# A decoder trunk on 8 cores: a 21st home for weights, smaller output chunks, another queue for two kinds of loads, fewer unread products

**Profile.** The page is one execution under the profiler, slowest core; times in us unless marked ns, Lnnn a source line. Parts: engine busy times, 40 slices in busy tenths (PEclk is TensorE's granted clock), DMA queues, the critical chain, the costliest instruction groups (busy, mean ns, idle before and its releaser), DMA issues.

```text
span 605.4 us, 11645 instructions; the slowest of 8 cores (599.0 to 605.4 us)
## 1 busy us (share of the span) xinstructions
PE 576.4 (95%) x5311; PEld 300.4 (50%) x5311; DVE 115.4 (19%) x275; ACT 91.0 (15%) x206; POOL 38.9 (6%) x72
## 2 busy tenths in 40 slices
PE   4999999999999999999999999999998979979995
PEld 1334334353333433345524956365796334835694
DVE  0000000000005112412311103211104158131112
ACT  1211001011000112120100101100101146401010
POOL 1300010000001300001200001200002100020000
PEclk9999999999999999999999999999999979989998
DMA  8999989999644476799999999999999999999991
GB/s 227 340 347 350 294 212 344 338 345 339 238 154 123 155 227 224 216 300 317 342 344 343 345 337 318 333 347 344 345 338 327 332 345 347 340 333 300 334 336 19
DMA packets 29601, 179.21 MB, mean 296 GB/s; under 512 B 6768, under 2 KB 7152, under 8 KB 8176
## 3 DMA queue, kind: packets, MB, share of 16 engines
q1 hardware_dynamic: 29408, 178.41, 88.1%
q10 hardware_dynamic: 144, 0.05, 0.0%
HBM read 178.19 MB, written 0.26 MB: 295 GB/s over the span
## 4 chain that ended last, share of the span: by engine, by line
PE 90%; DMA 6%; DVE 2%; issue 1%; ACT 1%; SPq 0%
PE bank L1139 25%; PE bank L1022 18%; PE bank L1189 17%; PE bank L1041 10%; PE bank L1007 9%; DMA dw_taps<-params 5%; PE bank L1248 4%; PE bank L1125 3%; DMA ring<-weights 1%; PE bank L1370 1%; PE bank L1259 1%; PE bank L1229 0%; PE bank L1057 0%; DVE add_x L823 0%; DVE x_fm L825 0%
## 5 line engine op out<-in xcount | busy, mean ns | idle before, releaser
L1139 PE MATMUL bank<-ring,xs 128*32 128x512 f32 (+3 forms) x1984 | 177.7, 514 | 9.4 <-issue 3.2
L1139 PEld LDWEIGHTS bank<-ring,xs 128*32 128x32 f32 x1984 | 91.8, 110 | 86.5 <-issue 73.4
L1022 PE MATMUL bank<-ring,xs 128*128 128x512 f32 x240 | 111.8, 615 | 7.9 <-DMA ring<-weights 7.9
L1022 PEld LDWEIGHTS bank<-ring,xs 128*128 128x128 f32 x240 | 44.9, 195 | 68.2 <-issue 63.7
L1189 PE MATMUL bank<-ring,h_fm 128*32 128x256 f32 x1408 | 77.7, 379 | 0.0
L1189 PEld LDWEIGHTS bank<-ring,h_fm 128*32 128x32 f32 x1408 | 65.7, 110 | 10.8
L1041 PE MATMUL bank<-ring,h_fm 128*64 128x512 f32 (+1 forms) x176 | 59.8, 602 | 0.0
L1007 PE MATMUL bank<-ring,xs 128*64 128x512 f32 (+1 forms) x256 | 54.8, 571 | 0.0
L1041 PEld LDWEIGHTS bank<-ring,h_fm 128*64 128x64 f32 (+1 forms) x176 | 21.6, 163 | 36.0 <-issue 36.0
L1007 PEld LDWEIGHTS bank<-ring,xs 128*64 128x64 f32 x256 | 17.1, 136 | 35.5 <-issue 34.6
L720 DVE SCALAR_TENSOR_TENSOR h<-bank,pre_inv,gate 128x256 f32<-128x256 f32 (+1 forms) x27 | 12.5, 464 | 115.5 <-ACT gate L606 115.5
(11 more groups left out here) (139 smaller groups left out, 285.0 us busy)
## 6 DMA issues: line engine op xcount, KB each, us to landing
ring<-weights SPq DMA_DIRECT2D x167, 1024.0 KB, 22.3
ring<-weights SPq DMA_DIRECT2D x4, 256.0 KB, 7.9
x_fm<-x_in SPq DMA_DIRECT2D x2, 192.0 KB, 4.3
x_fm<-x_in SPq DMA_DIRECT2D x1, 384.0 KB, 11.5
mix_a<-spatial SPq DMA_DIRECT2D x1, 384.0 KB, 25.4
sgu_gain<-sgu_gain_shift SPq DMA_DIRECT2D x4, 64.0 KB, 3.7
sgu_shift<-sgu_gain_shift SPq DMA_DIRECT2D x4, 64.0 KB, 17.7
out<-x_fm SPq DMA_DIRECT2D x2, 128.0 KB, 2.5
```

Source lines behind the costliest of these rows:

```text
L1022: ins = pe.matmul(sums(phase, unit)[:], xs[:, k, A_TOKENS], raw(piece)[:, j * WIDE:(j + 1) * WIDE], start=(k == 0), stop=(k == KT - 1))
L1139: ins = pe.matmul(to, xs[:, k, tokens(band)], rhs, start=(k == 0 and first == 0), stop=(k == KT - 1 and first + many == len(steps)))
```

**Timings so far.**

| | us |
|---|---|
| median of 3 runs | 607.97 (607.09 to 634.64) |
| the profiled execution | 607.21 |
| its span, slowest core (2) | 605.4 |
| spans of the 8 cores | 599.0 to 605.4 |
| TensorE (PE) busy | 576.4 (95%) |
| VectorE (DVE) busy | 115.4 (19%) |
| ScalarE (ACT) busy | 91.0 (15%) |
| GpSimd (POOL) busy | 38.9 (6%) |
| moved by DMA | 179.21 MB, mean 296 GB/s |

**Task.**

```python
for i in range(2):
    x = x + 0.5 * rms_norm(swiglu(rms_norm(x, g[0]), ...), g[1])   # D_FF 2816
    m = sgu_mixer(rms_norm(x, g[2])) if i == 0 else conv_mixer(rms_norm(x, g[2]))
    x = x + rms_norm(m, g[3])
    x = x + 0.5 * rms_norm(swiglu(rms_norm(x, g[4]), ...), g[5])

def sgu_mixer(h):            # chunks of 128 positions, 8 groups of 256
    u, v = split(gelu(h @ w_in))                       # 2048 each
    v = layer_norm(v)
    mixed = einsum('gts,bcsgd->bctgd', tril(w_spatial), chunks(v)) + bias
    return (u * mixed) @ w_out
def conv_mixer(h):
    a, gate = split(h @ w_pw1)                         # 1024 each
    y = depthwise_causal_conv(a * sigmoid(gate), 31 taps) + b_dw
    return silu(layer_norm(y)) @ w_pw2
```

**Modification.**

- The ring has 21 homes from piece 60 on, and 20 before. The 21st home lies in room that the first sub-layer used. For this, the 64 earliest tokens of x (side B) get tiles of their own, `x_b` and `xs_b`, and the work tiles of later sub-layers move.
- The output products of sub-layers 1, 2 and 3 run in chunks (2, 2, 4), (1, 2, 2, 2, 4) and (1, 2, 2, 2, 4) in place of (4, 4), (3, 4, 4) and (3, 4, 4).
- The product for u runs in two pairs of steps, each with both halves of the depth, and twice as many products of 256 columns in place of 512.
- Slabs 0 and 2 of the first piece and pieces 1, 3 and 5 are issued by ScalarE; the loads of x are split into sides A and B.
- The table of taps is issued by ScalarE after sub-layer 3's output.
- The unread products go from 7, 3, 5, 9 to 4, 1, 2, 4.

```diff
-        ("sgu", [((0, 1), PAIR), ((2, 3), PAIR), ((4, 5, 6, 7), M)], M, (4, 4), 2, 3),
-        ("ffn", [(n, M) for n in FFN_SUPERS], M, (3, 4, 4), 4, 5),
-        ("ffn", [(n, M) for n in FFN_SUPERS], M, (3, 4, 4), 6, 7),
+        ("sgu", [((0, 1), PAIR), ((2, 3), PAIR), ((4, 5, 6, 7), M)], M, (2, 2, 4), 2, 3),
+        ("ffn", [(n, M) for n in FFN_SUPERS], M, (1, 2, 2, 2, 4), 4, 5),
+        ("ffn", [(n, M) for n in FFN_SUPERS], M, (1, 2, 2, 2, 4), 6, 7),
...
+U_PAIRS = ((4, 5), (6, 7))
 for q, sub in enumerate(SUBS):
-    PIECES += [("in", q, s, half) for steps, _ in sub[SUPERS] for half in range(2) for s in steps]
+    for steps, _ in sub[SUPERS]:
+        PIECES += [("in", q, s, half) for part in (U_PAIRS if (q, steps[0]) == (1, 4) else (steps,)) for half in range(2) for s in part]
...
-RING = 20
-X_REST_AFTER = 1
+RING = 21
+
+FEWER, FROM_ALL = RING - 1, 60
+
+ISSUED_BY_ACT = (1, 3, 5)
+X_REST_BEFORE = 2
...
+def slot_of(n):
+    return n % FEWER if n < FROM_ALL else (n - FROM_ALL + FEWER) % RING
...
             load_x(0)
-            load_slab(0)
+            load_slab(sp, 1)
             load_x(1)
-            for j in range(1, SLABS):
-                load_slab(j)
+            load_slab(sp, 3)
             for n in range(1, len(PIECES)):
-                if n >= RING:
-                    sp.wait_ge(*used.at(PIECES[n - RING]))
-                sp.dma_start(w_raw[n % RING], weights[weight_row(PIECES[n])]).then_inc(raw_loaded[n % RING], 16)
-                if n == X_REST_AFTER:
+                if n in ISSUED_BY_ACT:
+                    continue
+                if n == FROM_ALL:
+
+                    sp.wait_ge(*used.at(("in", 1, 3, 1)))
+                    sp.wait_ge(*x_step.at((0, "B", "xs")))
+                elif n >= FEWER:
+                    sp.wait_ge(*used.at(PIECES[before_in_slot(n)]))
+                if n == X_REST_BEFORE:
                     load_x(2)
+                sp.dma_start(w_raw[SLOT[n]], weights[weight_row(PIECES[n])]).then_inc(raw_loaded[SLOT[n]], 16)
...
-                if n == PLACE["in", 5, 0, 0]:
-                    sp.wait_ge(*used.at(("out", 3, N_OUT[3] - 1)))
-                    sp.dma_start(dw_taps[:], params[:, O_DW:]).then_inc(par_loaded, 16)
...
         @block.scalar
         def _(act):
             act.dma_start(par[:, 0:O_DW_B], params[:, 0:O_DW_B]).then_inc(gains_loaded, 16)
+            load_slab(act, 0)
+            load_slab(act, 2)
+            for n in ISSUED_BY_ACT:
+                act.dma_start(w_raw[n], weights[weight_row(PIECES[n])]).then_inc(raw_loaded[n], 16)
             act.preload_act_table(ACT.Sqrt)
...
+                if q == 3:
+                    act.wait_ge(*used.at(("out", 3, N_OUT[3] - 1)))
+                    act.dma_start(dw_taps[:], params[:, O_DW:]).then_inc(taps_loaded, 16)
...
+            def u_chunk(part, half):
+
+                steps = U_PAIRS[part]
+                for band in M:
+                    if (part, half) == (0, 0):
+                        wait_sums(("in", 1, 2), band)
+                    for j in range(SLABS):
+                        k = SLABS * half + j
+                        for g in range(STRIPS):
+                            piece = ("in", 1, steps[g // 2], half)
+                            if band == M[0] and j == 0 and g % 2 == 0:
+                                pe.wait_ge(*loaded(piece))
+                            at = j * WIDE + (g % 2) * GD
+                            ins = pe.matmul(sums(("in", 1, 2), band)[strip(g), part * GD:(part + 1) * GD], xs[:, k, tokens(band)],
+                                            raw(piece)[:, at:at + GD], start=(k == 0), stop=(k == KT - 1))
+                            if band == M[-1] and j == SLABS - 1 and g % 2:
+                                ins.then_inc(used.now(piece), 1)
...
-                in_chunk(q, 2, 0, nothing, lambda pos: v_moment(pos) if pos < 2 else None)
+                u_chunk(0, 0)
+                u_chunk(0, 1)
+                u_chunk(1, 0)
                 for to in M:
                     mix(to)
-                in_chunk(q, 2, 1, nothing, nothing)
+                u_chunk(1, 1)
...
                 first_super(q)
-                keep_awake(7)
+                keep_awake(4)
                 add_taps()
-                keep_awake(3)
+                keep_awake(1)
                 channel_sums(0)
-                keep_awake(5)
+                keep_awake(2)
                 channel_sums(1)
-                keep_awake(9)
+                keep_awake(4)
                 out_chunks(q)
```

More of the change, by code:

```diff
@@ L74, with before_in_slot @@
 PIECES = []
+U_PAIRS = ((4, 5), (6, 7))
 for q, sub in enumerate(SUBS):
-    PIECES += [("in", q, s, half) for steps, _ in sub[SUPERS] for half in range(2) for s in steps]
+    for steps, _ in sub[SUPERS]:
+        PIECES += [("in", q, s, half) for part in (U_PAIRS if (q, steps[0]) == (1, 4) else (steps,)) for half in range(2) for s in part]
     PIECES += [("out", q, j) for j in range(N_OUT[q])]
 PLACE = {piece: n for n, piece in enumerate(PIECES)}
-RING = 20
-X_REST_AFTER = 1
+RING = 21
+FEWER, FROM_ALL = RING - 1, 60
+ISSUED_BY_ACT = (1, 3, 5)
+X_REST_BEFORE = 2
 TABLES_AFTER = 20
 SHIFT_AFTER = 26
+def slot_of(n):
+    return n % FEWER if n < FROM_ALL else (n - FROM_ALL + FEWER) % RING
+SLOT = [slot_of(n) for n in range(len(PIECES))]
+def before_in_slot(n):
+    same = [m for m in range(n) if SLOT[m] == SLOT[n]]
+    return same[-1] if same else None
 def weight_row(piece):
@@ L205, in sb @@
             return nc.alloc_sbuf_tensor_at(name, shape, F32, offset=region(n) if at is None else at)
[L207 to L212, removed]
+        x_fm, xs = sb("x_fm", [P, KT, P]), sb("xs", [P, KT, P])
+        ring_at = region(4 * (RING - 1) * PIECE)
+        b_at = region(8 * KT * B_OWN)
+        x_b, xs_b = sb("x_b", [P, KT, B_OWN], at=b_at), sb("xs_b", [P, KT, B_OWN], at=b_at + 4 * KT * B_OWN)
+        hidden = region(4 * FT * SLOTS)
+        h_fm = sb("h_fm", [P, FT, SLOTS], at=hidden)
+        ring = sb("ring", [P, RING, PIECE], at=ring_at)
+        w_raw = [ring[:, slot] for slot in range(RING)]
+        room = ring_at + 4 * RING * PIECE
+        h_bands = sb("h_bands", [P, FT, MID], at=room)
         v_a = sb("v_a", [P, 4, WIDE], at=room)
@@ L261, in build_trunk @@
         tap_own = sb("tap_own", [P, 2, KT, OWN], at=values)
-        ring = sb("ring", [P, RING, PIECE])
-        w_raw = [ring[:, slot] for slot in range(RING)]
+        tap_homes = (tap_at, tap_at + 4 * KT * OWN, values + 4 * 2 * KT * OWN, gate_at)
+        tap_dve = [sb(f"tap_dve{n}", [P, KT, OWN], at=home) for n, home in enumerate(tap_homes)]
         ident = sb("ident", [P, P])
@@ L300, in strip, with group_of @@
             return slice(BAND * g, BAND * (g + 1))
+        def group_of(g, n):
+            return STRIPS * n + g
         def half_rows(hh):
@@ L373, in build_trunk @@
         masked = Signal(sem("masked"), ["a", "b0", "b1"])
-        squared = Signal(sem("squared"), [(0, w) for w in (0, 1, "four", "two", "one")]
+        squared = Signal(sem("squared"), [e for n in range(2) for e in ((0, n, "A"), (0, n))] + [(0, w) for w in ("four", "two", "one")]
                          + [(1, side, w) for side in "AB" for w in ("eight", "four", "two", "one")]
@@ L377, in build_trunk @@
                             for w in ("eight", "four", "two", "one")])
-        xs_first = Signal(sem("xs_first"), range(KT))
+        xs_first = Signal(sem("xs_first"), [(side, k) for half in range(2) for side in "AB" for k in range(SLABS * half, SLABS * (half + 1))])
         func_done = Signal(sem("func_done"), in_units)
@@ L420, in raw @@
         def raw(piece):
-            return w_raw[PLACE[piece] % RING]
+            return w_raw[SLOT[PLACE[piece]]]
         def loaded(piece):
             n = PLACE[piece]
-            return raw_loaded[n % RING], 16 * (n // RING + (n % RING >= 1))
+            return raw_loaded[SLOT[n]], 16 * sum(SLOT[m] == SLOT[n] for m in range(1, n + 1))
         def complete(phase, unit):
@@ L464, in turn_emptied, with load_slab @@
             return turn_copied.at(use)
+        def load_slab(engine, j):
+            at = slice(j * WIDE, (j + 1) * WIDE)
+            engine.dma_start(w_raw[0][:, at], weights[weight_row(PIECES[0])][:, at]).then_inc(slab_loaded[j], 16)
         block = ctx.enter_context(nc.Block())
@@ L499, in _ @@
                         for b in M:
-                            sp.dma_start(s_bias[strip(g), b], sgu_bias[strip(b), 2 * g:2 * g + 2]).then_inc(sgu_loaded, 16)
-                        columns = slice(g * WIDE, (g + 1) * WIDE)
-                        sp.dma_start(sgu_gain[strip(g)], sgu_gain_shift[0, columns].partition_broadcast(BAND)).then_inc(sgu_loaded, 16)
+                            sp.dma_start(s_bias[strip(g), b], sgu_bias[strip(b), g:GROUPS:STRIPS],
+                                         allow_slow_non_contiguous=True).then_inc(sgu_loaded, 16)
+                        for n in range(2):
```

(65 more changed lines are left out.)

71 lines of the change are left out of this document (38 added, 33 removed).

**Effect.** Change in run time: +0.65%.

The kernel after took 612.79 us and the kernel before 607.64 us in the same comparison, each the median of 11 executions. The other nine took 607.84 to 613.68 us after and 606.07 to 607.97 us before. The ratio is 1.0065, with a 95% interval from 1.0048 to 1.0082: a small loss, clear of noise, and outside the range of the prediction.

A forecast was written before the change was run, and what follows sets the result against it. The prediction took TensorE, busy for 95% of the span, to bound the kernel. Its terms, 3.9 + 2 + 2.5 + 2.8 + 0.5 = 11.7 us, of which 11 were expected, gave 597 us, range 592 to 602.

The forecast's parts named there:

- the start a gain of 0.5 us: At the start, two queues bring the slabs sooner, but ScalarE issues first and scales x later: minus 0.5 us.
- way to the other side: TensorE at half clock through the convolution and at its output, plus a later start: about 611 us; slower had chance 0.03.
- The table of taps on its own queue: In the convolution, a table issued by ScalarE lands well before it is needed, ending VectorE's idling: minus 3.9 us.
- minus 2 us of slow clock: In the convolution, the earlier table of taps saves about 2 us of the taps' run at half clock.
- the fewer unread products: In the convolution, fewer unread products let TensorE take real work when it is ready: 2.5 us for all groups.
- 8.4 forecast: For the convolution: 3.9 us for the table of taps, 2 us of slow clock and 2.5 us for unread products.
- Loads 6 to 9 us ahead: Freeing u's pieces in pairs and one more home put the loads two to three pieces, 6 to 9 us, ahead.
- off the end: At the end, loads finish before 590 us and TensorE seven later, so loads do not set the end.
- The 2.8 us of such waits: Around the first half of the convolution's input product, TensorE's two waits for weights, 2.8 us in all, go away.
- the other terms: All but the start: 3.9 us table of taps, 2 slow clock, 2.5 unread products, 2.8 waits for weights.
- the 11 that were forecast: Whole kernel: the gain expected, 11 us, out of terms that sum to 11.7 us.

**Why the prediction was wrong.**

The main cause is the start: the loads of x, cut into rows of 512 and 256 bytes on SyncE's queue, had to take turns with 3 MB of weights in rows of 8 KB that ScalarE had put on a second queue. In the profile of the measured comparison, on core 2, ScalarE idled 12.9 us until the second load of x had landed, at 20 us, where before TensorE had begun to run without a gap at 10 us; core 3 started the first output product 10.2 us later than before. With the first loads back on one queue the kernel after took 645.55 us where it took 655.66 us unchanged and the kernel before 648.78 us, and on another chip 641.67, 650.44 and 643.73 us. These are 10.1 and 8.8 us of loss, which turn a gain of 2 to 3 us into a loss of 7. Both chips held TensorE at a lower clock; on a chip at full clock the kernel with one queue was not run.

Point by point:

- The prediction gave the start a gain of 0.5 us: two queues bring the first slabs sooner, less what ScalarE's issuing costs. This is the step that failed, by sign and by size: the start lost 10.2 us. It asked how early a queue can issue, and not what the DMA engines then do with two queues. They took turns by packet: from 8 to 12 us 147 packets of one queue against 153 of the other, 1.02 against 0.15 MB. The small rows of x, made smaller by the split into sides (four packets per partition and step where there was one), waited behind 8 KB rows of weights. The split of x was given no price at all. Each of the two changes alone is nearly free: with x split and everything on one queue, the second load of x landed at 6.8 us; with x whole beside the loaded second queue, it landed at 10.1 us and the kernel before lost at most about 2 us by it. Together they cost 10 us.
- The prediction's way to the other side named a later start, but by ScalarE's time for issuing three loads. ScalarE had issued them and scaled the first tiles by 7.2 us. Its time of about 611 us is near the measured 612.79 us by luck: the place was right, the mechanism was not, and its other half, TensorE at half clock through the whole convolution, did not come.
- The table of taps on its own queue: minus 3.9 us, and minus 2 us of slow clock. This held: VectorE's wait is gone, and the granted clock from 494 to 500 us on core 2 went from 0.51 to 1.00. With the fewer unread products (forecast 2.5 us; in the kernel with one queue all 24 put back cost 3.6 and 2.6 us) the stretch from the last input turned (its end, 485.01 and 492.91 us) to the convolution's output product (522.06 and 521.97 us) shrank from 37.1 to 29.1 us on core 3, by 8.0 us against 8.4 forecast.
- The clock did not fall to half through the convolution with 11 unread products instead of 24: on core 3 it was 1.00 from 495 to 525 us. From 525 to 540 us it was 0.89, and in the kernel before 0.89, 0.91 and 1.00 on cores 0, 2 and 3.
- Loads 6 to 9 us ahead: about right, and it did not show. TensorE was 10.2 us late on core 3, the loads ended about 4 us late, so they had gained some 6 us on TensorE. But the prediction left the loads "off the end", and this step failed too. A loss at the start, while the ring is full, makes the DMA engines stand idle (busy 34% of the time from 75 to 90 us on core 3, 82% before) and so moves the last load too. From 285 to 585 us they were 94% busy or more on core 3 in either kernel, with hardly any idle time to make up for it. The convolution gave TensorE its time back and could not give the loads theirs: on all six cores at full clock TensorE waited 1.3 to 4.7 us for weights in the last output product. The 2.8 us of such waits that were to go had been on core 2; core 3 had none before.
- Not foreseen: in four of nine executions two cores ran the last stage at a granted clock of 0.81, and these took about 613 us where the others took about 609 us. Why it comes in after and was not seen in nine executions of before is not settled, and with such counts it may be chance. Without it the kernel after would still be no faster: 607.8 to 610.6 us, against 606.1 to 608.0.

Had the start been neutral, the other terms would have had to show; on the two chips with the lower clock they made 1.6, 3.2 and 2.1 us. There no weights were late, and the table of taps was not either (it landed 4.8 us after its issue in the kernel before with two queues), so of the sum only the unread products and little else apply. What they make at full clock was not measured. An estimate from core 3: its last weights landed at 593.86 us and its work ended 9.9 us later, at 603.8 us; with everything up to then 10.2 us earlier it would end at 593.6 us, where before ended at 599.0 us. That is a gain of some 5 us, not the 11 that were forecast, because the last load would then set the end.

**What to carry to other kernels.**

When a small load that something waits for and a large load are in flight on two queues, compare the lengths of their rows: here the small one got as many turns as the large one, and each turn of the large one was a row of 8 KB. Put the first small inputs ahead of the large ones on one queue, keep their rows long, and use the second queue only for what is small itself. And where a full ring makes the loads stand still, count time lost before that point twice: for the engine, and for the last load. A later saving of TensorE's time then reaches the end only as far as the last load lets it.

**What was not expected of the hardware.**

- Two queues with work moved equal numbers of packets (174 and 175 in 4 us) and 1.22 against 0.09 MB. Beside a second queue with rows of 2 KB the split x landed at 11.1 us, beside one with 3 MB more in rows of 8 KB at 20.1 us.
- A 124 KB load needed 27.4 us from issue to landing behind queued 1 MB loads of its own queue, 8.6 us on a queue of its own beside them (both on core 3), and 4.8 us on the first queue when that was nearly empty.
- The chips differ: the same kernel before took 607.6 us on one and 643.0 to 648.8 us on two others, where the granted clock was 0.81 to 0.95 from about 270 us on. No load was late on those two, so a gain that comes from late loads can't show there.
